# Gate columns with high and low weight halves side by side: two products per depth part

**Profiler page.** The page is one execution under the profiler, slowest core; times in us unless marked ns, Lnnn a source line. Parts: engine busy times, 40 slices in busy tenths (PEclk is TensorE's granted clock), DMA queues, the critical chain, the costliest instruction groups (busy, mean ns, idle before and its releaser), DMA issues. The chain is left out here.

```text
span 1609.7 us, 23024 instructions
## 1 busy us (share of the span) xinstructions
PE 1553.9 (97%) x8916; PEld 1352.4 (84%) x8916; DVE 688.9 (43%) x1122; ACT 635.3 (39%) x1359; POOL 306.6 (19%) x297
## 2 busy tenths in 40 slices
PE   8799999999999999999999999999999888999997
PEld 3688888888888888888888899999999787888886
DVE  1654420233333332201020277777775567555553
ACT  2885311333222222113111255545454275555451
POOL 1552000000000000000000021111213125665662
PEclk9899999999999999999999999999999999999999
DMA  9332521222222111312122455655545584666651
GB/s 358 99 115 66 190 99 48 84 72 79 72 78 72 72 59 64 105 46 99 53 76 72 168 164 135 183 135 146 140 92 157 187 257 149 199 194 194 199 183 53
DMA packets 127940, 201.77 MB, mean 125 GB/s; under 512 B 12523, under 2 KB 75457, under 8 KB 120934
## 3 DMA queue, kind: packets, MB, share of 16 engines
q1 hardware_dynamic: 127846, 200.49, 39.4%
HBM read 122.42 MB, written 52.86 MB: 109 GB/s over the span
## 5 line engine op out<-in xcount | busy, mean ns | idle before, releaser
L502 PE MATMUL bank<-h_hi,w_hi 128*128 128x512 f32 (+1 forms) x840 | 324.8, 387 | 0.0
L504 PE MATMUL bank<-h_hi,w_lo 128*128 128x512 f32 (+1 forms) x840 | 323.1, 385 | 0.0
L503 PE MATMUL bank<-h_lo,w_hi 128*128 128x512 f32 (+1 forms) x840 | 322.9, 384 | 0.0
L502 PEld LDWEIGHTS bank<-h_hi,w_hi 128*128 128x128 f32 x840 | 158.4, 189 | 31.2 <-issue 0.2
L504 PEld LDWEIGHTS bank<-h_hi,w_lo 128*128 128x128 f32 x840 | 158.2, 188 | 31.2
L503 PEld LDWEIGHTS bank<-h_lo,w_hi 128*128 128x128 f32 x840 | 158.3, 188 | 31.0 <-issue 0.2
L878 DVE SCALAR_TENSOR_TENSOR work<-work,coef 128x504 f32<-128x504 f32 (+1 forms) x84 | 62.3, 742 | 239.8 <-ACT work L658 239.8
L502 PE MATMUL bank<-w_hi,h_hi 128*128 128x512 f32 (+1 forms) x448 | 164.5, 367 | 0.0
L503 PE MATMUL bank<-w_lo,h_hi 128*128 128x512 f32 (+1 forms) x448 | 164.1, 366 | 0.0
L504 PE MATMUL bank<-w_hi,h_lo 128*128 128x512 f32 (+1 forms) x448 | 164.1, 366 | 0.0
L648 ACT ACTIVATE work<-bank 128x512 f32<-128x512 f32 (+1 forms) x72 | 40.4, 562 | 296.7 <-PE bank L504 296.7
(11 more groups left out here) (237 smaller groups left out, 2768.1 us busy)
## 6 DMA issues: line engine op xcount, KB each, us to landing
H<-spectrum SPq DMA_DIRECT2D x192, 128.0 KB, 2.3
stage<-in_w_in SPq DMA_DIRECT2D x18, 1024.0 KB, 5.7
s_hy<-work SPq DMA_DIRECT2D x48, 256.0 KB, 2.2
x<-s_hy SPq DMA_DIRECT2D x8, 1024.0 KB, 5.6
kq<-s_k SPq DMA_DIRECT2D x32, 256.0 KB, 4.7
v<-s_v SPq DMA_DIRECT2D x32, 256.0 KB, 5.0
mb<-s_rows SPq DMA_DIRECT2D x32, 256.0 KB, 5.7
late<-in_x SPq DMA_DIRECT2D x16, 512.0 KB, 5.0
```

Source lines behind the costliest of these rows:

```text
L502: pe.matmul(out, lhs[0], rhs[0], start=(k == 0), stop=False)
L503: pe.matmul(out, lhs[0], rhs[1], start=False, stop=False)
L504: return pe.matmul(out, lhs[1], rhs[0], start=False, stop=(k == KD - 1))
```

**Starting point.**

| | before |
|---|---|
| measured runs, us | 1604.7, 1611.88, 1611.21 (median 1611.21) |
| profiled execution, us | 1611.5 |
| its span, us | 1609.7 |
| mean granted TensorE clock | 0.991 |
| TensorE busy | 1553.9 us (97%) |
| VectorE busy | 688.9 us (43%) |
| ScalarE busy | 635.3 us (39%) |
| GpSimd busy | 306.6 us (19%) |
| DMA, hardware queue | 200.49 MB, 39.4% of 16 engines' span |

**Reference program.**

```python
hl = rms_norm(xl, pre_gain[l]) * (1.0 + scale_l[:, None]) + shift_l[:, None]
qk_l, v_l, o_l, zm_l, g_l, hy_l, zh_l = split_proj(hl @ w_in[l])
...
gates = (g + b_gates).astype(jnp.float32).reshape(bsz, L, 4, MLSTM_HEADS).transpose(2, 0, 3, 1)
...
logf = jax.nn.log_sigmoid(f_pre)
bcum = jnp.cumsum(fc, axis=-1)
...
m_new = jnp.maximum(b_last + m, jnp.max(src, axis=-1))
```

**Modification.** The host still pads the gate columns to four groups of 32, of which four columns each are used. Now `w_lo` of the gate block holds, in each group, a copy of the high weights in columns 0 to 3 and the low weights in columns 8 to 11. The product of `w_lo` with `h_hi` so gives two of the three old products at once, in separate rows, and `w_hi` with `h_lo` gives the third. The rows of the low part are read back with four more transfers, into buffers that are used later, and VectorE adds them (`join_rows`). The other columns of `w_lo` keep what was there; their rows aren't read. VectorE's split of the next weights moves ahead of the second accumulation, the third load of 1 MB moves from the store of tile V0 to that of V0 + 2, and the first two gate sums move from V0 + 2 to V0 + 4.

```diff
@@ -109,12 +109,13 @@
 ROOT_D = float(math.sqrt(D))
 N_MOD = 8
 HC = HEADS * NT
-
-
-GATE_LOADS = {G0 + 2: 1, V0: 2, V0 + 4: 3}
+LOW_ROW = 8
+
+
+GATE_LOADS = {G0 + 2: 1, V0 + 2: 2, V0 + 4: 3}
 ROWS_IN, ENDS_OUT, CHAIN_IN, MPREV_OUT, MPREV_IN, BIAS_IN, ROWS_OUT, GATE_OUT, COLS_OUT = (
     V0 + 1, V0 + 5, V0 + 6, V0 + 7, V0 + 8, V0 + 9, V0 + 12, V0 + 14, V0 + 17)
-GATE_SUMS, TURN_ROWS = {V0 + 2: (0, 1), V0 + 8: (2, 3)}, V0 + 14
+GATE_SUMS, TURN_ROWS = {V0 + 4: (0, 1), V0 + 8: (2, 3)}, V0 + 14
 LOG_FORGET, EXP_ROWS, TAKE_COLS = V0 + 3, V0 + 11, V0 + 15
 
 
@@ -354,8 +355,8 @@
                         sp.wait_ge(stored[slot], 16 * len(range(slot, V0, 4)))
                     sp.wait_ge(lo_ready, NT)
                     for dr in range(2):
-                        for dst, kind in ((ipre, 0), (fpre, 1)):
-                            r0 = 32 * (2 * dr + kind)
+                        for dst, kind, row in ((ipre, 0, 0), (fpre, 1, 0), (bsum, 0, LOW_ROW), (logf, 1, LOW_ROW)):
+                            r0 = 32 * (2 * dr + kind) + row
                             sp.dma_start(dst[:, dr, :],
                                          s["gates"][r0:r0 + HEADS, :].rearrange("h (c t) -> (h c) t", t=P))\
                               .then_inc(rows_in, 16)
@@ -539,7 +540,11 @@
             weights(2)
             for n, (t0, width) in enumerate([CTX_T] + LAT_T, G0):
                 pe.wait_ge(bank_free, n - 3)
-                channels_tile(n % 4, 0, 0, t0, width)
+                out = bank[n % 4][:, 0:width]
+                for k in range(KD):
+                    pe.matmul(out, w_lo[:, 0, k, 0:P], h_hi[:, k, t0:t0 + width], start=(k == 0), stop=False)
+                    mm = pe.matmul(out, w_hi[:, 0, k, 0:P], h_lo[:, k, t0:t0 + width], start=False, stop=(k == KD - 1))
+                mm.then_inc(tile_ready, 1)
             def sum_gate(c):
 
                 pe.wait_ge(rows_set, 2)
@@ -710,7 +715,7 @@
             for n, (t0, width) in enumerate([CTX_T] + LAT_T, G0):
                 plain(n, n % 4, n // 4, width, ACT.Identity, gbias[:, 0:1])
             def log_forget():
-                act.wait_ge(rows_in, 64)
+                act.wait_ge(rows_set, 4)
                 act.activation(logf, fpre, ACT.Abs).then_inc(act_row, 1)
                 act.wait_ge(act_row, 1)
                 act.activation(logf, logf, ACT.Exp, scale=-1.0).then_inc(act_row, 1)
@@ -833,6 +838,16 @@
                 dve.tensor_tensor(w_lo[:, par, :, 0:width], stage[:, par, :, 0:width],
                                   w_hi[:, par, :, 0:width].bitcast(F32), ALU.subtract).then_inc(w_lo_ready, 1)
 
+            def split_gate():
+
+                by_kind = lambda t, par, first: t[:, par, :, 0:P].rearrange("p k (g j) -> p k g j", g=4)\
+                    [:, :, :, first:first + HEADS]
+                dve.wait_ge(w_hi_ready, 3)
+                dve.wait_ge(tile_ready, K_TILES - 2)
+                dve.tensor_copy(by_kind(w_lo, 0, 0), by_kind(w_hi, 0, 0))
+                dve.tensor_tensor(by_kind(w_lo, 0, LOW_ROW), by_kind(stage, 0, 0), by_kind(w_hi, 0, 0).bitcast(F32),
+                                  ALU.subtract).then_inc(w_lo_ready, 1)
+
             normalise(0)
             normalise(1)
             split(0, 0, None)
@@ -899,7 +914,7 @@
                     m, _, width = k_tile(n - 1)
                     taps(n - 1, (n - 1) % 4, n - 1, (n - 1) % 2, width, m, 1 if width == T_CTX else TILE // ROW)
                 if n == K_TILES - 2:
-                    split(2, 0, K_TILES - 2, P)
+                    split_gate()
             def accumulate_gate(c):
 
                 dve.wait_ge(gate_in, 16 * (c + 1))
@@ -914,9 +929,14 @@
                         ins = dve.tensor_scalar(gacc[c % 2], stage_g[:, 0, :], svec[:, 0, 0:1], None, ALU.mult)
                     ins.then_inc(gate_step, 1)
 
+            def join_rows():
+                dve.wait_ge(rows_in, 128)
+                dve.tensor_tensor(fpre, fpre, logf, ALU.add).then_inc(rows_set, 1)
+                dve.tensor_tensor(ipre, ipre, bsum, ALU.add).then_inc(rows_set, 1)
+
             def scan_rows():
                 row = lambda t, dr, back=False: t[:, dr, ::-1] if back else t[:, dr, :]
-                dve.wait_ge(rows_in, 64)
+                dve.wait_ge(rows_set, 4)
                 dve.wait_ge(act_row, 3)
                 dve.scalar_tensor_tensor(logf, fpre, 0.0, logf, ALU.min, ALU.subtract).then_inc(dve_row, 1)
                 dve.wait_ge(dve_row, 1)
@@ -982,8 +1002,9 @@
             dve.memset(ones, 1.0).then_inc(rows_set, 1)
             dve.memset(logroot, 0.5 * math.log(DH)).then_inc(rows_set, 1)
             accumulate_gate(0)
+            split(4, 0, V0)
             accumulate_gate(1)
-            split(4, 0, V0)
+            join_rows()
             accumulate_gate(2)
             scan_rows()
             accumulate_gate(3)
```

**Effect.** The edit hardly moved the run time (-0.47%).

| | before | after |
|---|---|---|
| median, us | 1609.68 (4 runs, 1604.7 to 1611.88) | 1601.72 (4 runs, 1600.27 to 1604.13) |
| ratio of the times | | 0.9953, 95% interval 0.9936 to 0.9971 |
| span of the profiled execution, us | 1609.7 | 1602.3 |
| its mean granted TensorE clock | 0.991 | 0.987 |
| TensorE instructions | 8916 | 8876 |

The kernel became faster by 8.0 us in the medians (1601.72 / 1609.68 is 0.9951), and by 0.47% by the ratio in the table, whose interval allows 0.29% to 0.64%. Forty products are gone, eight in each of the five gate tiles. The timeline of ScalarE of the changed kernel answers to the earlier trace rows: the evictions of the 512-column gate tiles come 3.63 us apart instead of 5.44 us, and those of v tiles are as before.

A forecast was written before the change was run, and what follows sets the result against it. The prediction took TensorE to bound the kernel, so dropping one gate product in three would cut 24.6 us to 16.4 us. It summed 1611.2 - 8.2 = 1603.0 us, with a range of 1598.0 to 1606.0 us.

The forecast's parts named there:

- The sum: Five gate tiles, 2.88 + 4 x 5.44 = 24.6 us; two products of three leave 16.4 us, a gain of 8.2 us.
- The next weights arrive in time: ScalarE's cast at 183.8 to 185.7 us, VectorE's subtraction done near 188.1 us, before TensorE gets there near 189.0 us.
- What the old order would have cost: Second gate accumulation, standing before VectorE's subtraction, would end at 192.3 us and stall TensorE over 5 us.
- move with the same cost: The two gate sums on TensorE go to a later place at unchanged cost; no size given.
- The longer gate-row chain: Eight row transfers, 1.6 us more queue time, two VectorE additions near 0.42 us each; three banks of slack, no stall.
- the strongest way to end slower: Row loads queue behind megabyte loads and gate stores, ScalarE held over 24 us, banks fill: about 1615 us; slower 0.03.
- The chances: For the whole kernel: faster by over 0.5% 0.50, within 0.5% 0.47, slower 0.03.

**Why the prediction was right, and where a step was off.**

The cause of the gain is the third of the gate products that is gone. TensorE is busy throughout this part of the projection, at a granted clock of 1.00, and the five gate tiles went from 24 to 16 products each. From the eviction of the last k tile to that of the last gate tile the time fell from 24.66 to 16.45 us, by 8.21 us. (Counted from one k tile earlier it fell from 30.10 to 21.89 us.) With three products put back and every other part of the change kept, the longer of these two stretches was 30.11 us and the kernel took 1609.42 us, ratio 1.0001 (0.9988 to 1.0014) to the kernel before.

**The sum.** The forecast took the pace of evictions, 5.44 us for a 512-column tile and 2.88 us for a 256-column tile, multiplied it to 24.6 us and took off a third, 8.2 us, for 1603.0 us. Measured were 8.21 us in the stage, 7.96 us between the medians, and 1601.72 us in the median. The forecast started from 1611.21 us, the median of three runs before; over four runs it is 1609.68 us. That makes up for the 1.3 us between forecast and result, which is less than the spread of four runs of either kernel (7.2 us and 3.9 us).

A product with both halves on the stationary side takes its place in a tile at 3.63 us / 16 = 0.227 us, like one of the old 24 in 5.44 us, so columns of that side that stood empty carried the low weights for nothing. The Trainium skill, page "TensorE: Matmul & The Clock Gate", section "Step-by-step: what each phase is for", says that a product's throughput is the number of moving columns, one a cycle; the trace agrees, as the moving columns stayed the same and so did the 0.227 us. By the rate of that page of the Trainium skill, at 2.4 GHz, an estimate of the gain would be 8 x (4 x 512 + 256) columns / 2.4 GHz = 7.7 us; the measured 8.21 us decides, as a 512-column product here takes 0.227 us and not 512 columns / 2.4 GHz = 0.213 us.

**The next weights arrive in time.** The low half of the next weights is made by a cast on ScalarE and a subtraction on VectorE. The forecast had the cast at 183.8 to 185.7 us, the subtraction done near 188.1 us and TensorE there near 189.0 us. Measured: 184.12 to 186.01 us for the cast, 188.33 us and 189.08 us. The slack is 0.75 us in the profiled execution.

**What the old order would have cost: a step that was too small.** In the old order VectorE's second gate accumulation stands before that subtraction. The forecast put a stall of over 5 us on it, from an accumulation that would end at 192.3 us and a subtraction of 2.29 us behind it. With the subtraction put back behind the second accumulation, TensorE idled 7.17 us, and the third v tile's eviction came 10.05 us later; the kernel took 1611.01 us, ratio 1.0009 (0.9996 to 1.0023) to the kernel before. Two things were missing. The forecast left the accumulation where it was, at the time of its load of 1 MB before. But in the shorter stage two gate stores and the load of the next weights followed that load within 1.4 us, where before the first of them came 3.3 us behind it and the weights 9.1 us behind. It left at 183.92 us instead of 183.46 us and took 6.0 us to land instead of 4.8 us, and the accumulation ended at 193.97 us. The landing time goes with this company in every kernel traced: 4.8 us before and 4.9 us with three products put back, 5.7 to 6.1 us in the four with the shorter stage. And the idle TensorE fell to the lower of its two clock levels, 0.50, which the forecast did not count: near 2.7 us more behind the stall. The Trainium skill, page "TensorE: Matmul & The Clock Gate", section "What's actually happening", describes two levels, 1.2 GHz for an idle and 2.4 GHz for a busy engine; the granted clock of 0.50 and 1.00 around the stall agrees.

**The gate sums "move with the same cost".** Two small TensorE sums of what VectorE accumulated for the output gate moved two tiles later. The forecast is true of the move, but it says too little. In the new place they cost 6.62 - 5.44 = 1.18 us, as in the old one. With the sums left in the old place the kernel took 1608.92 us, ratio 0.9993 (0.9979 to 1.0006): TensorE waited 4.39 us for the second accumulation, and lost 2.1 us more at the lower clock. The move is needed for the shorter stage: without it, by the traces, 6.49 us of the 8.21 us go.

**The longer gate-row chain costs nothing that shows.** The chain from the gate rows in DRAM to the scan rows has four more loads and two more additions. The forecast gave it three banks of slack, and named as the strongest way to end slower, at about 1615 us, that ScalarE would be held in this chain for over 24 us. That figure does not follow from its own terms: behind three banks of 5.44 us, 16.3 us, a hold of 24 us leaves a stall of near 8 us, for about 1611 us. Nothing of the kind happened. Without the four extra loads and the two additions the kernel took 1602.32 us, ratio 0.9957 against 0.9953 with them, and evictions stood at the same places, once an offset of 0.48 us from before the gate tiles is taken off. The two additions ran at 196.57 and 196.91 us, and ScalarE, which needs them, came at 200.68 us after its fourth v eviction.

**The chances.** They were near even between over and within 0.5%, as 8.2 us is 0.51%. The ratio of 0.9953 lies just within, and its interval reaches both sides, so the runs do not settle on which side the kernel lies. At the projection's end the profiled executions stood 7.88 us apart (evictions at 907.30 and 899.42 us), near the 8.21 us less the 0.30 us by which the changed one was late before the gate tiles. Behind the handover to the filter stage it was 7.0 us (first load of the spectrum buffer at 937.2 and 930.2 us). Both had TensorE idle 3.5 us there; the granted clock of the next five microseconds was 0.66 before and 0.50 after. First the stretch of the kernel before, then that of the changed one; the granted clock is the third number from the end:

```profile
910.90:915.90 5.00, 5.00 (x30) 5.00 (x31) 3.75 (x6) 2.42 (x4) 0.24 (x2) 0.66 0.87 284
```

```profile
903.00:908.00 5.00, 5.00 (x24) 5.00 (x25) 3.25 (x5) 2.35 (x4) 0.24 (x2) 0.50 0.86 283
```

In the other four kernels, whose work there is the same, the five microseconds at the same place had 0.72 without the joined rows, 0.67 with three products put back, and 0.50 with the subtraction put back and with the sums put back. From the projection's last eviction to the first load of the spectrum buffer it took 29.7 to 29.9 us in the three executions with 0.66 to 0.72, and 30.8 to 31.0 us in the three with 0.50. So the lower clock there goes with near 1 us, and the profiled execution of the changed kernel had it. The shorter stage does not decide it, as the kernel without the joined rows has that stage too; with one execution of each kernel, what does decide it is not shown. A clock that differs in this way fits how runs of one kernel spread over some microseconds, though that this alone makes the spread is not shown.

**What to carry to other kernels.**

Where the stationary side has empty columns, put the second half of a split weight there: two partial products come for one, if their rows can be added later off the path. Before shortening a stage, list what other engines do during it and shift each step by the gain: here two steps (VectorE's split and the gate sums) would have cost 10.05 us and 6.49 us of a gain of 8.21 us, and 0.75 us was left after the reordering. Look at the transfers too: those that moved closer together took longer to land, so a step that waits for one does not keep its time. Price a stall of TensorE at its idle time and the time at the lower clock behind it.

**What was not expected of the hardware.**

After an idle stretch of 7.17 us TensorE started at a granted clock of 0.50, which is 1.2 GHz, and the 12 of its 512-column products that start from 196.84 to 201.53 us were 0.43 us apart instead of 0.227 us; that made a stall of 7.17 us cost 10.05 us. After one of 4.39 us two sums and seven or eight products ran so, and the stall cost 6.49 us. At the handover between two stages an idle stretch of 3.5 us was followed by a granted clock that differed between executions of the same work: 0.66 to 0.72 over the next 5 us in three of them and 0.50 in three others, which went with near 1 us. A load of 1 MB landed after 4.8 and 4.9 us where the next transfer was issued 3.0 us or more behind it, and after 5.7 to 6.1 us where two stores and another load of 1 MB were issued within 1.4 us.
